# A router that reads its statistics per token, and a tail whose gate products take uncentred tiles

## The chip, the cores and the metric

The kernel runs on one core of one Trainium2 chip. The metric is the time of one execution in device microseconds (us). All arithmetic is in float32.

## The reference

Two transformer blocks over 256 tokens with 1,024 features. The first block (two layers of attention, gating, Fourier mixing and an MLP) and the first part of the second block (a linear recurrence beside gated linear attention) are not touched. What matters is the rest of the second block:

```
h = layer_norm(ALPHA * h + y @ w_out, ln1_g, ln1_b)
logits = h @ w_router + b_router
top_val, top_idx = top_k(logits, 4);  gates = softmax(top_val)
m = sum over the 4 chosen experts of gate * expert(h)      # 32 experts
    expert(x): hdn = x @ w_up + b_up; clipped gate and up halves;
               ((up + 1) * gate * sigmoid(1.702 * gate)) @ w_down + b_down
h = layer_norm(ALPHA * h + m, ln2_g, ln2_b)
h = h + sigmoid(h @ w_ple_gate + b_ple) * (p @ w_ple)
```

The layer norms take mean and variance over the 1,024 features of a token. ALPHA is 2 to the power 1/4.

## The kernel before, in words

Activations lie with features on partitions: eight tiles `k` of 128 features by 256 tokens (`XS`, `HN`, `YB`). Each engine runs an instruction list of its own, in program order, and they meet only at semaphores. Weights stream from HBM in chunks of 2 MB. SP issues all of these transfers from one queue into a ring of nine slots in SBUF, in a fixed order; from the tenth chunk on the transfer `i` waits until chunk `i - 8` has been used (`s_used`). The ninth slot (`SM1`, slot 7) holds the small weights of the side input until then, so its first load waits for `full(("pw", 7))`, the last product that reads them.

PSUM has eight banks. `F` is a planner of them at build time: `take` hands out the next bank of a pool and waits until its former content has been read (`s_free`), and `s_full` tells the reader that it is written.

**Ahead of the router.** Line 1074 makes the first half of `w_out_2` (tiles `z` 0 to 3), line 964 the second half. DVE adds them to the residual (line 2553). The mean over all features is a product with a matrix of ones, one for each tile, between the others (`joint_mean`, line 1062). DVE takes the mean off all eight tiles (2558), ACT squares them (1889), PE sums the squares by another product with ones (496), ACT and DVE make 1/sqrt, DVE scales (2561), ACT adds the bias (1896, tile `HN`). Then come the logits, sixteen products of 32 columns each (1096), and sixteen transposes (1106) that make `HTM`, tokens on partitions, from which the experts' tokens are gathered. `side(k)` (1050) is the product `p @ w_ple`, read into `PW` by ACT.

**The routing.** DVE takes the four best of each token, a mask (2584) and the gates (2590). PE makes each token's position within its expert by products with a triangle and with ones (1111 to 1114), turns the gates (1119) and gathers (1142) the tokens of the first experts: a product of `HTM` with a selection matrix. Ahead of the positions stands a wait for three small loads that SP issues between the weights (`iota`, `tri` and `b_up_rows`, lines 2922, 2923 and 2930).

```
pe.wait_ge(s_sm3, 48)      # iota, tri, b_up_rows
pe.wait_ge(s_msk, 1)
```

**The experts.** 32 experts in order, each with four chunks of `w_up` (line 1279) and two of `w_down` (1316), for up to 64 tokens; an expert with up to 96 takes a "broad" branch with extra products. The gathering for the next expert stands within the expert before. Their outputs are accumulated in four PSUM banks (`accap`). A third, dense branch is there for experts with still more tokens and does not run on these inputs.

**The tail.** DVE adds the scaled `HN` to the accumulated tiles (2732), PE takes the mean (1404), DVE takes it off (2736), ACT multiplies with `ln2_g` into `ZG` with a 257th column for the bias (1978), PE makes eight products of `w_ple_gate` with `ZG` (1416), each behind the other, with a one-column product for `b_ple` (1417). Meanwhile the squares are summed (1980, 2741, 1422), and DVE makes `r`, 1/sqrt of the variance (2746 to 2751). A loop over the eight tiles then makes the normalized tile (2758), the read-out of the gate (2760), ACT's sigmoid (1989), and the last product and sum (2767, 2768). SP writes the output in three parts.

## Time and profile before

| what | before |
|---|---|
| median of 3 runs | 2329.14 us (2327.41 to 2331.44) |
| the profiled execution, its own time | 2326.71 us |
| its span, first to last instruction | 2324.9 us |
| busy PE / DVE / ACT / POOL | 2224.5 / 772.2 / 463.1 / 154.1 us |
| mean granted clock of TensorE | 0.994 of full speed |
| data moved | 601.15 MB, mean 259 GB/s |
| last chain by engine | PE 77%, DMA 19%, DVE 2%, ACT 1% |

The span is what the rows of the trace are laid out in; the profiled execution's own time is 1.8 us longer. Times of rows count from the span's start. "PE" rows are matmuls and "PEld" rows the loads of their stationary operand, which run beside them. A float32 product is recorded as two instructions, a transpose as one. "SPq" rows are transfers being issued, not transfers under way. A time in brackets is the engine's idle time ahead of the row, with what ended it.

### The profile page before, as it was taken

To read this page: it belongs to the slowest core of one execution; us is meant where nothing else is said; L and a number is where in the kernel's file an instruction comes from. 1 tells how busy PE (TensorE), PEld (TensorE's weight loads), DVE (VectorE), ACT (ScalarE), POOL (GpSimd) and SP (SyncE) were. 2 spreads that over 40 slices of the span, in tenths; PEclk is the share of its full clock that TensorE was granted. 3 is DMA by queue.
4 is the path that set the end of the run, shared out by engine and by line. 5 is a ranking of instruction groups with operands and counts; after the bars stand their busy time and mean duration, and the time that the engine had idled before them with its cause. 6 is when DMAs were issued, how large, how long until landed. Compare 5 with 4: busy or idle time off the path is not lost.

```text
span 2324.9 us, 27569 instructions
## 1 busy us (share of the span) xinstructions
PE 2224.5 (96%) x11292; PEld 1453.6 (63%) x11292; DVE 772.2 (33%) x1789; ACT 463.1 (20%) x1056; POOL 154.1 (7%) x162
## 2 busy tenths in 40 slices
PE   6999999999999999999999999999999899989998
PEld 4777888888887688887688853333333333333336
DVE  2245554578525420004665322121211111111114
ACT  3255411100024542002543210000000000000003
POOL 1000211144301000000000000000000000000000
PEclk9999999999999999999999999999999999999999
DMA  9722212134215534434323768999999999999993
GB/s 401 298 104 109 109 73 109 73 119 171 109 73 192 207 149 162 160 145 176 145 109 139 293 257 337 427 428 427 428 427 428 427 427 428 426 428 427 428 428 141
DMA packets 44263, 601.15 MB, mean 259 GB/s; under 512 B 4704, under 2 KB 7520, under 8 KB 7904
## 3 DMA queue, kind: packets, MB, share of 16 engines
q1 hardware_dynamic: 43696, 595.40, 63.0%
q10 hardware_dynamic: 432, 3.87, 0.4%
q8 instruction: 95, 1.56, 0.3%
q14 instruction: 40, 0.33, 0.0%
HBM read 598.20 MB, written 1.05 MB: 258 GB/s over the span
## 4 chain that ended last, share of the span: by engine, by line
PE 77%; DMA 19%; DVE 2%; ACT 1%; issue 0%; POOL 0%; SPq 0%; POOLq 0%; PEldq 0%; DVEq 0%; ACTq 0%
DMA RG<-in_w_up 13%; PE PS L1279 9%; PE PS L964 8%; PE PS L709 7%; PE PS L1316 6%; PE PS L744 6%; PE PS L693 5%; DMA BIG<-in_w_up 5%; PE PS L796 5%; PE PS L542 3%; PE PS L657 3%; PE PS L782 2%; PE PS L1142 2%; PE PS L1175 2%; PE PS L481 2%; PE PS L1416 1%
## 5 line engine op out<-in xcount | busy, mean ns | idle before, releaser
L2636 DVE TENSOR_SCALAR STAT<-PS 128x256 f32<-128x256 f32 x64 | 27.2, 425 | 704.1 <-PE PS L1279 683.6
L1279 PE MATMUL PS<-RG,XS 128*64 128x512 f32 x864 | 194.8, 597 | 16.5 <-DMA RG<-in_w_up 16.5
L1279 PE MATMUL PS<-BIG,XS 128*64 128x512 f32 x848 | 189.4, 595 | 18.8 <-DMA BIG<-in_w_up 18.8
L1465 ACT ACTIVATE BIG<-PS 128x256 f32<-128x256 f32 (+2 forms) x197 | 82.0, 431 | 441.6 <-PE PS L709 138.9
L1279 PEld LDWEIGHTS PS<-BIG,XS 128*64 128x64 f32 x848 | 58.5, 137 | 141.9 <-issue 103.0
L1279 PEld LDWEIGHTS PS<-RG,XS 128*64 128x64 f32 x864 | 58.5, 136 | 139.3 <-issue 106.3
L1925 ACT ACTIVATE STAT<-STAT 128x256 f32<-128x256 f32 x64 | 26.6, 416 | 587.9 <-DVE STAT L2636 587.9
L2045 DVE TENSOR_SCALAR HOLD<-PS 128x256 f32<-128x256 f32 x27 | 11.4, 423 | 380.5 <-PE PS L517 277.9
L964 PE MATMUL PS<-XS,RG 128*128 128x256 f32 x576 | 130.5, 384 | 5.0 <-DVE XS L2079 4.1
L964 PEld LDWEIGHTS PS<-XS,RG 128*128 128x128 f32 x576 | 110.0, 193 | 21.5 <-issue 6.9
L1316 PE MATMUL PS<-BIG,CAT 128*64 128x512 f32 x528 | 119.4, 598 | 0.8 <-DVE CAT L2662 0.8
L2797 POOL TENSOR_TENSOR HN<-HN 128x256 f32<-128x256 f32 x84 | 63.1, 751 | 628.6 <-ACT HN L1493 205.3
L693 PE MATMUL PS<-HN,RG 128*128 128x256 f32 x448 | 97.6, 380 | 0.5 <-ACT HN L1514 0.5
L693 PEld LDWEIGHTS PS<-HN,RG 128*128 128x128 f32 x448 | 85.2, 190 | 12.3 <-issue 0.9
L796 PE MATMUL PS<-BIG,RG 128*128 128x256 f32 x384 | 83.4, 379 | 0.0
L796 PEld LDWEIGHTS PS<-BIG,RG 128*128 128x128 f32 x384 | 73.1, 190 | 9.8
L1316 PEld LDWEIGHTS PS<-BIG,CAT 128*64 128x64 f32 x528 | 35.2, 136 | 68.8 <-issue 62.2
L1142 PE MATMUL PS<-CAT,XS 128*128 128x256 f32 x280 | 67.1, 384 | 2.6 <-DVE HOLD L2648 2.3
L1175 PEld LDWEIGHTS PS<-STAT,CAT 64*128 64x128 f32 x512 | 47.0, 186 | 30.5 <-issue 26.4
L542 PE MATMUL PS<-HN,RG 128*128 128x256 f32 x288 | 65.6, 382 | 0.0
L1933 ACT ACTIVATE CAT<-PS 128x512 f32<-128x512 f32 x32 | 19.1, 597 | 232.7 <-PE PS L1316 220.6
L1175 PE MATMUL PS<-STAT,CAT 64*128 64x256 f32 x512 | 63.9, 389 | 0.8 <-ACT CAT L1933 0.8
(432 smaller groups left out, 3574.2 us busy)
## 6 DMA issues: line engine op xcount, KB each, us to landing
RG<-in_w_up SPq DMA_DIRECT2D x54, 2048.0 KB, 38.7
BIG<-in_w_up SPq DMA_DIRECT2D x53, 2048.0 KB, 38.8
BIG<-in_w_down SPq DMA_DIRECT2D x33, 2048.0 KB, 40.2
RG<-in_w_ff SPq DMA_DIRECT2D x23, 2048.0 KB, 7.6
RG<-in_w_ada SPq DMA_DIRECT2D x19, 2048.0 KB, 9.8
RG<-in_w_in SPq DMA_DIRECT2D x18, 2048.0 KB, 8.3
EXT<-in_w_down SPq DMA_DIRECT2D x11, 2048.0 KB, 40.3
SM<-in_w_up SPq DMA_DIRECT2D x11, 2048.0 KB, 40.3
```

What stands on the lines that cost most here:

```text
L542: m = pe.matmul(banks[b][:, 0:256], w[:, k, c0:c0 + 128], N[:, k, :], start=k == 0, stop=k == 7)
L657: m = pe.matmul(banks[b][:, 0:256], w[:, k, 128 * (n % 4):128 * (n % 4) + 128], own(CAT, s)[:, k, :], start=i == 0, stop=i == 7)
L693: m = pe.matmul(banks[b][:, 0:256], w[:, k, 128 * n:128 * n + 128], own(HN, s)[:, k, :], start=k == 0, stop=k == 7)
L709: m = pe.matmul(banks[b][:, 0:256], w[:, k, :], a[:, k, :], start=not first and k == 0, stop=k == 3, skip_group_check=True)
L744: return pe.matmul(banks[b[j]][:, 256 * half:256 * half + 256], w, a, start=first and half == 0, stop=last, skip_group_check=True)
L796: m = pe.matmul(banks[b][:, 0:256], w[:, k, :], own(FFH, s)[:, k, :], start=k == 0, stop=k == 31)
L964: m = pe.matmul(banks[b][:, 0:256], w[:, k, 128 * n:128 * n + 128], src[:, k, 0:256], start=k == 0, stop=k == 7)
L1142: m = pe.matmul(banks[b][:, 256 * i:256 * i + 256], HTM[:, tt, 256 * j + 128 * i:256 * j + 128 * i + 128], SEL[:, tt, :], start=tt == 0, s ...
L1175: m = pe.matmul(accap(4 * h + j), YV[rows, 128 * j:128 * j + 128], SCT[rows, :], start=False, stop=ex == NEXP - 1, skip_group_check=True)
L1279: i = pe.matmul(banks[b][64 * h:64 * h + 64, :], XG[:, 4 * (c % 2) + kk, 64 * r:64 * r + 64], w[:, kk, 512 * h:512 * h + 512], start=False ...
L1316: m = pe.matmul(banks[b][64 * h:64 * h + 64, :], AVT[:, i:i + 64], w[:, kk, 512 * h:512 * h + 512], start=c + kk == 0, stop=c == 1 and kk ...
L1465: i = act.activation(dst, banks[b][rows, part], fn)
```

## The change

There are two independent parts.

**Router.** The tiles are no longer centred or normalized before they are transposed. Each product multiplies a raw tile of `XS` with a matrix of 160 columns: the identity (128) and the router's weights times `ln1_g` (32). So a product gives the transposed tile and its part of the logits. With tokens on partitions, DVE takes mean and variance of a token by `bn_stats` and `bn_aggr`, sums the partial logits, corrects them by the mean and the scale of the token, and ACT writes `HTM` normalized with a scale and a bias per partition. The gain and bias of the layer norm are put in when XG is read out. The 160-column matrices and the column sums of the weights are made by DVE in `router_weights`, within the last group of the stage before. Two of the eight side products stand behind the positions now. `HN`, which the tail needs, is made by two transposes in each of the experts 12 to 19 (`h1_tile`).

**Tail.** `ZG` is begun while the last expert runs (`gate_begun`), and finished by one DVE operation for each tile from the accumulated sums, without the mean taken off. The gate products run on it, with two more columns for gain and bias. The mean comes from a sum of the eight tiles on POOL and one product with ones, the variance as mean of squares less square of the mean. The mean is taken off when a tile is read out, which takes DVE more operations for a tile.

```diff
+            def upright(g, tt):
+                b = take(("t", g, tt))
+                for i, k in enumerate(TILES[g]):
+                    if tt == 0:
+                        read_out(("z", k))
+                    m = pe.matmul(banks[b][:, 160 * i:160 * i + 160], XS[:, k, tt * 128:tt * 128 + 128], RTK[k], start=True, stop=True)
+                m.then_inc(s_full[b], 1)
...
+            b = take(("cs",))
+            pe.wait_ge(s_rt, 1)
+            pe.matmul(banks[b][:, 0:64], ONE1, GBS, start=True, stop=True).then_inc(s_full[b], 1)
             for n in range(4):
                 lin2("z", "w_out_2", 1, n, YB)
-                for k in ((0, 1), (2, 3), (4,), (5,))[n]:
-                    joint_mean(k)
-            joint_mean(6)
-            side(0)
-            side(1)
-            joint_mean(7)
-            side(2)
-            side(3)
-            mean(("ln1",), range(8), SIDE, ones)
-            for k in range(4, 8):
+            F.pool, F.turn = [0, 1, 2, 3, 4, 5], 0
+            for g in range(3):
+                for tt in range(2):
+                    upright(g, tt)
+            F.pool, F.turn = [6, 7, 0, 1, 2, 3], 0
+            for k in range(6):
                 side(k)
-            F.pool, F.turn = [0, 1, 2, 3], 0
-            b = take(("lg",))
-            for tt in range(2):
-                for k in range(8):
-                    if tt == 0:
-                        pe.wait_ge(s_h1, k + 1)
-                    m = pe.matmul(banks[b][:, tt * 32:tt * 32 + 32], HN[:, k, tt * 128:tt * 128 + 128], s2("w_router", 8, 32)[:, k, :],
-                                  start=k == 0, stop=k == 7)
...
+            pos_bank = take(("pos",))
             pe.wait_ge(s_sm3, 48)
             pe.wait_ge(s_msk, 1)
...
+            side(6)
+            side(7)
+            b = take(("gt",))
             pe.wait_ge(s_gts, 1)
...
+                if 12 <= ex < 20:
+                    b = take(("hn", ex - 12))
+                    h1_tile(b, ex - 12).then_inc(s_full[b], 1)
```

ACT, in the router and for the gathered tokens:

```diff
+            act.wait_ge(s_norm, 1)
+            for g in range(3):
+                n = len(TILES[g])
+                for tt in range(2):
+                    b = full(("t", g, tt))
+                    act.activation(HTM[:, tt, 384 * g:384 * g + 128 * n].rearrange("p (k d) -> p k d", k=n),
+                                   banks[b][:, 0:160 * n].rearrange("p (k c) -> p k c", k=n)[:, :, 0:128],
+                                   ACT.Identity, scale=RS[:, tt:tt + 1], bias=NMR[:, tt:tt + 1]).then_inc(s_free[b], 1)
+                for k in range(2 * g, 2 * g + 2):
+                    evac(PW[:, k, :], ("pw", k))
             act.wait_ge(s_rmx, 1)
             for tt in range(2):
                 act.activation(TM[:, tt, :], LGT[:, tt, :], ACT.Exp, bias=c4b[:, tt, 2:3]).then_inc(s_rex, 1)
...
             def gathered(key, j):
-                evac(XS_[:, 2048 + 512 * j:2560 + 512 * j], ("xg",) + key, part=slice(0, 512))
+                b = full(("xg",) + key)
+                for i in range(2):
+                    k = 2 * j + i
+                    m = act.activation(XG[:, k, :], banks[b][:, 256 * i:256 * i + 256], ACT.Identity,
+                                       scale=s2("ln1_g")[:, k:k + 1], bias=s2("ln1_b")[:, k:k + 1])
+                m.then_inc(s_free[b], 1)
```

DVE in the tail, and POOL:

```diff
+            dve.wait_ge(s_zg, 1)
+            for k in range(8):
+                dve.scalar_tensor_tensor(ZG[:, k, 0:256], accap(k), s2("ln2_g")[:, k:k + 1], ZG[:, k, 0:256], ALU.mult, ALU.add).then_inc(s_zg, 1)
             for k in range(8):
                 dve.scalar_tensor_tensor(XS[:, k, 0:256], HN[:, k, 0:256], AL, accap(k), ALU.mult, ALU.add).then_inc(s_zz, 1)
-            b, n, m = FZ.at["mu",]
-            dve.wait_ge(s_zfull[b], m)
-            for k in range(8):
-                dve.tensor_tensor(XS[:, k, 0:256], XS[:, k, 0:256], banks[b][:, 0:256], ALU.subtract).then_inc(s_zzc, 1)
...
+            step(dve.tensor_copy(MU, banks[b][:, 0:256]))
+            step(dve.tensor_tensor(tm, MU, MU, ALU.mult))
+            step(dve.tensor_tensor(v, banks[b][:, 256:512], tm, ALU.subtract))
+            dve.tensor_scalar(v, v, 0.0, 1e-5, ALU.max, ALU.add).then_inc(s_zfree[b], 1)
...
             def gate(k):
                 b, n, m = FZ.at["e", k]
-                dve.tensor_tensor(XS[:, k, 0:256], ZG[:, k, 0:256], r, ALU.mult).then_inc(s_zn2, 1)
+                step(dve.scalar_tensor_tensor(XS[:, k, 0:256], MU, s2("ln2_g")[:, k:k + 1], ZG[:, k, 0:256], ALU.mult, ALU.subtract))
+                dve.tensor_tensor(XS[:, k, 0:256], XS[:, k, 0:256], r, ALU.mult).then_inc(s_zn2, 1)
                 dve.wait_ge(s_zfull[b], m)
-                dve.tensor_tensor(EV[:, k, :], banks[b][:, 0:257], STAT[:, 0:257], ALU.mult).then_inc(s_zfree[b], 1)
+                step(dve.tensor_tensor(SC[:, k, :], banks[b][:, 256:258], ZB[:, k, :], ALU.add))
+                dve.scalar_tensor_tensor(EV[:, k, :], MU, SC[:, k, 0:1], banks[b][:, 0:256], ALU.mult, ALU.subtract).then_inc(s_zfree[b], 1)
+                dve.wait_ge(s_zfree[b], n)
+                dve.tensor_tensor(EV[:, k, :], EV[:, k, :], r, ALU.mult).then_inc(s_zev, 1)
...
+            for k in range(1, 8):
+                pool.wait_ge(s_zz, k + 1)
+                if k > 1:
+                    pool.wait_ge(s_zadd, k - 1)
+                a = HOLD[:, 0:256] if k > 1 else XS[:, 0, 0:256]
+                pool.tensor_tensor(HOLD[:, 0:256], a, XS[:, k, 0:256], ALU.add).then_inc(s_zadd, 1)
```

`step` counts the instruction on a semaphore of DVE's own and waits for it, so the next one starts behind its end. In the broad branch `XG2` is made by a product and a sum where a copy stood.

## Rows read from the trace of the kernel before

**Rows 1.** The chain that ended last, 1490 to 2325 us: start, duration, what.

```profile
2228.50 38.77 DMA RG<-in_w_up
```

**Rows 2.** Stretches of 20 us: length, busy by engine, PEclk, DMA share, GB/s.

```profile
1340.00:1360.00 20.00, 19.70 (x112) 12.83 (x112) 3.65 (x16) 5.45 (x10) 0.00 (x0) 0.84 0.13 37
...
2220.00:2240.00 20.00, 17.61 (x92) 6.13 (x90) 1.61 (x4) 1.01 (x2) 0.00 (x0) 1.00 1.01 427
```

**Rows 3.** Timeline, 1296 to 1357 us: start, duration, engine, line.

```profile
1296.24 1.38 SPq L2892 DMA_DIRECT2D BIG<-in_w_up  x3
...
1302.67 16.30 SPq L2892 DMA_DIRECT2D RG<-in_w_up  x2
...
1327.77 3.63 PE L1050 MATMUL PS<-SM 128*128 128x256 f32 x16
...
1332.36 5.82 PE L1096 MATMUL PS<-SM,HN 128*128 128x32 f32 x32 [0.96 <-ACT HN L1896]
...
1340.41 0.23 DVE L2584 TENSOR_TENSOR MISC<-MISC 128x64 f32<-128x64 f32 x1
...
1341.22 0.55 PEld L1111 LDWEIGHTS PS<-MISC,HOLD 128*128 128x128 f32 x2
...
1343.12 1.08 PE L1119 MATMUL PS<-MODT,MISC 128*32 128x128 f32 x16
...
1344.50 6.33 PE L1142 MATMUL PS<-CAT,XS 128*128 128x256 f32 x24 [0.30 <-DVE CAT L2697]
...
1356.55 0.33 SPq L2892 DMA_DIRECT2D RG<-in_w_up  x1
```

**Rows 4.** The source line that loads `b_up_rows`, with its time to landing.

```profile
L2930 SPq DMA_DIRECT2D CAT<-in_b_up_rows x1: 721/721/721, 1319.0 to 1319.0; - x1
...
DMA to landing us min/median/max: 16.6/16.6/16.6
```

**Rows 5.** Groups of ACT and POOL by form: count, busy us, mean ns of one.

```profile
L1465 ACT ACTIVATE HN<-PS 128x256 f32<-128x256 f32 x8 | 3.0, 381 | 31.9 <-PE PS L1050 31.7
...
L2836 POOL TENSOR_TENSOR RG<-RG 128x512 f32<-128x512 f32 x20 | 35.5, 1773 | 139.9 <-DVE CAT L2175 139.9
L2850 POOL TENSOR_TENSOR HN<-BIG 128x256 f32<-128x256 f32 x32 | 30.4, 954 | 40.9 <-PE PS L744 40.9
```

**Rows 6.** Short stretches, columns as in rows 2; PEclk is third from the end.

```profile
1053.00:1056.00 3.00, 0.58 (x2) 0.50 (x2) 2.90 (x9) 0.00 (x0) 0.00 (x0) 0.50 1.02 437
...
1336.00:1336.50 0.50, 0.50 (x6) 0.50 (x5) 0.00 (x0) 0.00 (x0) 0.00 (x0) 0.61 0.84 360
...
1346.00:1346.50 0.50, 0.50 (x3) 0.41 (x2) 0.23 (x1) 0.00 (x0) 0.00 (x0) 0.65 0.00 0
```

**Rows 7.** Timeline of the tail, 2283 to 2322 us.

```profile
2283.69 2.74 DVE L2732 SCALAR_TENSOR_TENSOR XS<-HN,PS 128x256 f32<-128x256 f32 x8 [9.50 <-PEq L1387]
...
2289.16 3.72 PE L1416 MATMUL PS<-BIG 128*128 128x257 f32 x16 [1.21 <-ACT BIG L1978]
...
2297.34 0.42 DVE L2746 TENSOR_SCALAR HOLD<-PS 128x256 f32<-128x256 f32 x1 [1.70 <-PE PS L1422]
...
2301.41 0.42 DVE L2758 TENSOR_TENSOR XS<-BIG,STAT 128x256 f32<-128x256 f32 x1
...
2305.03 0.42 DVE L2758 TENSOR_TENSOR XS<-BIG,STAT 128x256 f32<-128x256 f32 x1
...
2305.70 0.42 DVE L2767 TENSOR_TENSOR CAT<-CAT,HN 128x256 f32<-128x256 f32 x1
...
2306.15 0.42 DVE L2768 TENSOR_TENSOR CAT<-CAT,HN 128x256 f32<-128x256 f32 x1
...
2306.50 0.42 DVE L2758 TENSOR_TENSOR XS<-BIG,STAT 128x256 f32<-128x256 f32 x1
...
2320.96 0.42 DVE L2768 TENSOR_TENSOR CAT<-CAT,HN 128x256 f32<-128x256 f32 x1
```

**Rows 8.** Timeline of POOL, 560 to 700 us: six dependent adds of 256 columns.

```profile
682.63 5.06 POOL L2797 TENSOR_TENSOR HN<-HN 128x256 f32<-128x256 f32 x6 [7.98 <-DVE XS L2079]
```

More of the change, by code:

```diff
@@ L1357, in dense @@
                     m.then_inc(s_used, 1)
-            for tt in range(2):
-                for half in range(2):
-                    read_out(("ht", tt, half))
+            for g in range(3):
+                for tt in range(2):
+                    read_out(("t", g, tt))
             pe.wait_ge(s_sel, 1)
@@ L1369, in _ @@
             pe.load(few[0], FLAG[0:1, 0:1])
+            for k in range(2, 8):
+                read_out(("pw", k))
             lower_biases()
@@ L1899, in _ @@
                 act.activation(TM[:, tt, :], LGT[:, tt, :], ACT.Exp, bias=c4b[:, tt, 2:3]).then_inc(s_rex, 1)
-            for tt in range(2):
-                for half in range(2):
-                    evac(HTM[:, tt, 512 * half:512 * half + 512], ("ht", tt, half), part=slice(0, 512))
+            for k in range(6, 8):
+                evac(PW[:, k, :], ("pw", k))
             evac(GTT, ("gt",))
@@ L2000, in _ @@
             with nc.body("act_dense", parent=fork, valid_engines=[mybir.EngineType.Activation]):
+                for k in range(8):
+                    b, n, m = FG.at["hn", k]
+                    act.wait_ge(s_dfull[b], m)
+                    h1_tile(b, k)
+                    act.wait_ge(s_h1, k + 1)
+                    act.sem_inc(s_dfree[b], 1)
                 for ex in range(NEXP):
@@ L2550, in _, with added @@
             joined(7)
[L2551 removed]
+            def added(k):
                 b = full(("z", k))
                 dve.scalar_tensor_tensor(XS[:, k, 0:256], XS[:, k, 0:256], AL, banks[b][:, 0:256], ALU.mult, ALU.add).then_inc(s_free[b], 1)
[L2554 to L2558 removed]
@@ L2559, in _ @@
-            r = rstd(("ln1",), 1e-5)
-            for k in range(8):
-                dve.scalar_tensor_tensor(XS[:, k, 0:256], XS[:, k, 0:256], s2("ln1_g")[:, k:k + 1], r, ALU.mult, ALU.mult).then_inc(s_zn, 1)
-            brt = s2("b_router").rearrange("p (o e) -> p o e", o=1).broadcast_to([128, 2, 32])
-            b = full(("lg",))
-            dve.tensor_tensor(LGT, banks[b][:, 0:64].rearrange("p (a e) -> p a e", a=2), brt, ALU.add).then_inc(s_free[b], 1)
-            freed(("lg",))
+            for k in range(4):
+                added(k)
@@ new lines, in _ @@
+            b = full(("cs",))
+            D.up(dve.tensor_copy(GBC2[:, 0:32], banks[b][:, 0:32]))
+            dve.tensor_tensor(GBC2[:, 32:64], banks[b][:, 32:64], s2("b_router"), ALU.add).then_inc(s_free[b], 1)
+            for k in range(4, 8):
+                added(k)
+            for g in range(3):
+                n = len(TILES[g])
+                for tt in range(2):
+                    b = full(("t", g, tt))
+                    t = banks[b][:, 0:160 * n].rearrange("p (k c) -> p k c", k=n)
+                    D.up(dve.bn_stats(BNS[:, tt, 6 * g:6 * g + 6], t[:, :, 0:128]))
+                    D.up(dve.tensor_reduce(LP[:, tt, g, :], t[:, :, 128:160].rearrange("p k e -> p e k"), AX.X, ALU.add))
@@ new lines, in _ @@
+            dve.wait_ge(s_dve, D.n)
+            for tt in range(2):
+                D.up(dve.bn_aggr(MV[:, tt, :], BNS[:, tt, :]))
+            dve.wait_ge(s_dve, D.n)
+            dve.tensor_scalar(VE, MV[:, :, 1], 1e-5, None, ALU.add).then_inc(s_var, 1)
+            per32 = [128, 2, 32]
+            step(dve.tensor_reduce(RAW, LP.rearrange("p a g e -> p a e g"), AX.X, ALU.add))
+            freed(("cs",))
+            step(dve.tensor_tensor(TMU, GBC2[:, 0:32].rearrange("p (o e) -> p o e", o=1).broadcast_to(per32),
+                                   MV[:, :, 0:1].broadcast_to(per32), ALU.mult))
@@ L2569, in _ @@
+            step(dve.tensor_tensor(RAW, RAW, rb, ALU.mult))
+            step(dve.tensor_tensor(LGT, RAW, GBC2[:, 32:64].rearrange("p (o e) -> p o e", o=1).broadcast_to(per32), ALU.add))
             for tt in range(2):
@@ L2784, in _ @@
                     dense(ex)
+                gate_begun()
                 dve.wait_ge(s_dact, 8 * NEXP)
```

195 lines of the change are left out of this document (111 added, 84 removed).

## The prediction

> **What bounds the kernel now.** I read the page first, then the chain of waits, then stretches of time, then the timeline round the two edited places. PE is busy almost everywhere, but in the second half a busy PE is not what sets the time. In the chain of the last 700 us nearly every second piece is a transfer of `w_up` of about 38.7 us [rows 1], and there the DMA engines move 427 GB/s with no gap [rows 2]. The experts' weights arrive as one gapless stream of 2 MB transfers, and the last expert ends a fixed time behind the last of them. So an edit inside the experts is free as long as PE keeps ahead of the stream, and a microsecond saved before the first expert is a whole microsecond of gain, because the stream stands still just there: between 1340 and 1360 the DMA share is 0.13 [rows 2]. All nine ring slots are filled by then and the next transfer leaves only when the first chunk has been used, at 1356.55 [rows 3]. After the stream comes a tail of some 40 us without DMA, in which each microsecond counts too. So there are two sums: by how much the first use of a chunk comes sooner, and by how much the tail changes.
>
> **Router: what is removed and added.** The change takes away eight running mean products, the centring, the product with the squares, and the logits, sixteen narrow products that ran 5.82 us at a slowed clock, and only then the transposes [rows 3]. It adds sixteen 128x160 products that transpose and give partial logits at once. A 128x256 product takes 0.43 us (3.63 us for 8) [rows 3]; by columns 0.27 us each, 4.3 us in all, at once behind the last product of `w_out_2`. DVE then has six `bn_stats` and six small reductions, about 0.75 us a pair (estimate between the 0.42 us of 256 columns and the 0.23 us of 64), and some ten dependent steps of about 0.25 us [rows 3]. The last `z` product now ends near 1316.9, two microseconds sooner than before (its mean products are gone; before, the issue of `in_b_up_rows` at 1319.0 marks it [rows 4]), so the logits are ready near 1325 and the mask near 1327, where before it was ready at 1340.6 [rows 3]. The gates need the exponentials, which now stand on ACT behind six transposed tiles and six read-outs of 0.38 us [rows 5]: near 1330. Taken alone that is 11.6 us sooner: gates at 1331.3, two PW products and the gate transposes behind them, gathers at 1332.9 for 1344.5.
>
> **What is late next.** Ahead of the position products PE waits for three small loads, and the edit leaves that wait in place. The third, `in_b_up_rows`, is issued when the last `z` is full and lands 16.6 us later, at 1335.6 [rows 4]. It is slow because it stands in SP's queue behind seven loads of 2 MB (five put in from 1296.2 on, two more from 1302.7 to the last `z`) [rows 3], 4.9 us each at 427 GB/s. Issuing it two microseconds sooner changes nothing: it lands when the seven have. Before, PE came to this wait at 1341.2 and found it over; now PE comes at about 1328 and stands for 7 us. Queued behind PE's wait are the positions, PW tiles 6 and 7, the gate transposes and the gathers; SP's ninth slot waits for PW tile 7 as well.
> [...]
>
> **The sum for the router.** From 1335.7: positions 1.9 us at half clock (1341.22 to 1343.12), then two PW tiles that formerly ran earlier (0.86 us each at full clock, 1.73 at half), then gate transposes 1.08 us at half, then the three gathers [rows 3]. The clock matters. In the stretch before, it stood at 0.50 through the narrow products and came back at 1346.3, 1.8 us into the gathers, which are wide [rows 6]. And in the 3 us from 1053 on, where PE was busy for 0.58 us, it stood at 0.50 too [rows 6]. With 7 us of idle now I take it as half when the positions start. If it stays so until 1346.3 as before: gathers start at 1342.2 and end at 1349.5 instead of 1350.8, a gain of 1.3 us. If it is full all along: start 1335.7 + 1.1 + 1.7 + 0.6 = 1339.1, end 1344.3, a gain of 6.5 us. The PW products are as wide as the gathers, behind which it came back, so I expect it back during or soon behind them: gathers at 1341 to 1342.2, ending at 1346.3 to 1347.8, a gain of 3.0 to 4.5. I take 3.5.
> [...]
>
> **What is covered.** The weights for the new products (some 3.4 us on DVE: 1000 copied columns, two products, reductions) are made near 1278; the next thing PE wants of DVE is `joined(5)` at 1288.7, which would then be done near 1285.5. The SM slot's load leaves near 1341 instead of 1331.43; it needs 5 us of an idle stretch of DMA that lasts until 1353 and its chunk is used near 1394. XG's read-out in two parts, 0.76 us for 0.60, is behind PE's bias products of 2.2 us. The broad expert's extra DVE step (0.46 us) ends near 1384, PE asks at 1387. The two transposes for each `h1` tile in experts 12 to 19 (0.3 us) fall where PE is busy for only 17.61 of 20 us [rows 2], over 3 us free in an expert of six transfers; uncovered, all eight would cost 2.5 us. `gate_begun` (some 3.5 us) falls into DVE's 9.5 us of idle time ahead of the tail [rows 7].
>
> **The tail.** Removed: the mean products and the centring ahead of the gate products, which start at 2284.3 instead of 2289.2 [rows 7], and eight tiny bias products; PE's own end would move from 2319.4 (2289.2 and 8 tiles of 3.7 us with the square's product) to about 2316.7. But `r` does not come sooner in proportion. DVE first makes ZG (2.74 us), then the sums z (2.74 us), so POOL starts at 2287.3. It makes seven dependent adds, for which six took 5.06 us [rows 8]: 0.9 us each, ended near 2294.2 with some disturbance. Then the two products (0.43 us each and 0.4 until DVE starts: 1.25 us), then the 4.07 us from 2297.34 to 2301.41 plus three more dependent steps of 0.46: `r` at about 2301.0, only 0.4 us sooner. From there DVE is the bound. Before, a tile cost it 4 operations, 1.47 us (2305.03 to 2306.50) [rows 7], and it waited for PE at the end. Now: two dependent and one free of 0.46, 0.46 and 0.34, a tiny one of 0.23, one of 0.34, and the old pair of 0.46 and 0.34: 2.63 us. Eight make 21.1 us: end at 2322.1 instead of 2321.4, 0.7 us later, though PE is done 5 us before. Bounds: adds of 0.85 us [rows 8] to 1.1 us (0.95 beside DVE's work [rows 5] and 0.15 between) and 0.1 us a tile give 1.1 sooner to 2.0 later.
> [...]
>
> **Sum.** 3.5 - 0.7 = 2.8 us less. The profiled execution took 2326.71 (span 2324.9 and 1.8 around it), so 2323.9; the median of the runs is 2.4 above it: 2329.1 becomes 2326.3. From the bounds: 7.6 less to 0.7 more, 2321.5 to 2329.8.
>
> **Rivals.**
> A, the small load does not hold PE (it lands as soon as it is issued earlier): 11.6 - 0.7, 2318.2. For it: nothing but that it is small. Against: rows 4. 0.13.
> B, the clock is full from the positions on or back at once: 6.5 - 0.7, 2323.3. Against: the half clock in the idle stretch of rows 6. 0.13.
> C, slower: POOL's serial sum in the tail. Its place is the mean's product, which PE and then DVE wait for. At the price of an add of 512 columns, 1.77 us [rows 5] and 0.15 between, seven take 13.4 instead of 6.3: 4.3 us slower in all, 2333.4. The kernel is slower from 1.3 us an add, by over 0.2% from 2.0. Against: 0.84 us in a chain [rows 8]. 0.08.
> D, nothing: the start is gained but the stream of weights ends as before, since it was not idle for that cause; only the tail's 0.7 is left, 2329.8. Against: the 0.13 share. 0.06.
> The forecast has 0.60. Within 0.2% (4.7 us), about what a measurement here can tell, lie the forecast and D, less what a low clock gives; over it A and B; slower a part of C. Faster 0.28, same 0.65, slower 0.07. The range is 2321.0 to 2330.5: the bounds, with a little towards C; A and most of C are left out.
>
> **What the profile would show.** Right: PE idle for some 7 us ending at the landing of `in_b_up_rows` near 1335.6; mask long ready; a granted clock of 0.5 behind it; gathers near 1341.5; the stream ending as much sooner as the first chunk's use; in the tail gate products from 2284.3 less the shift, `r` nearly where it was, DVE without gaps to the end at 2.6 us a tile. Wrong: no idle ahead of the positions (A), gathers near 1339 (B), a late mean product (C), a stream that ends at the old time (D), or e7 waited for by DVE, which would make the tail up to 3.6 us shorter.

## The result

Five runs of the changed kernel took 2338.81 us (2338.07 to 2342.25), beside 2328.46 us (2327.41 to 2331.44) for the kernel before: ratio 1.0052, 95% interval [1.0042, 1.0063]. It is about 12 us slower. The forecast was 2326.3 in a range of 2321.0 to 2330.5. The profiled execution took 2338.07, and its span is 2334.9 (2324.9 before). So 3.2 us of it lie outside the span, where 1.8 did before.

The profile after, in the order of the prediction. First the router: timeline of PE and SP's queue, 1324 to 1352 us, columns as in rows 3.

```profile
1324.02 3.73 PE L1070 MATMUL PS<-SM 128*128 128x256 f32 x16 [1.65 <-ACT XS L1908]
...
1335.07 0.60 PE L1109 MATMUL PS<-MISC,HOLD 128*128 128x32 f32 x2 [7.32 <-issue]
...
1336.77 3.37 PE L1070 MATMUL PS<-SM 128*128 128x256 f32 x8
1340.07 0.64 PE L1119 MATMUL PS<-MODT,MISC 128*32 128x128 f32 x16
1340.64 5.45 PE L1143 MATMUL PS<-CAT,XS 128*128 128x256 f32 x24
...
1348.11 2.37 PE L1280 MATMUL PS<-RG,XS 128*64 128x512 f32 x10
...
1351.81 0.33 SPq L2985 DMA_DIRECT2D RG<-in_w_up  x1
```

PE stands 7.32 us ahead of the position products and starts them at 1335.07, where the forecast had `b_up_rows` land. ("Issue" is the profile's word for a wait whose end it can't put down to anything; after_placed, below, names the load.) The gathers start at 1340.64 and the tenth transfer leaves at 1351.81 instead of 1356.55 [rows 3]: 4.7 us sooner, of which 0.4 was there ahead of the router. Up to here the forecast holds.

Then PE's timeline where the experts begin, 1370 to 1437 us.

```profile
1370.19 3.60 PE L1317 MATMUL PS<-EXT,CAT 128*64 128x512 f32 x16
1376.39 1.28 PE L1162 MATMUL PS<-CAT,MODT 32*64 32x512 f32 x8 [2.59 <-issue]
...
1407.80 3.68 PE L1143 MATMUL PS<-CAT,XS 128*128 128x256 f32 x8 [2.28 <-DVE HOLD L2715]
...
1424.65 1.15 PE L1244 MATMUL PS<-CAT,SM 32*128 32x256 f32 x16 [0.55 <-DVE SM L2731]
...
1431.65 1.98 PE L1162 MATMUL PS<-CAT,MODT 32*64 32x512 f32 x8 [5.85 <-issue]
1433.56 2.78 PE L1176 MATMUL PS<-STAT,CAT 64*128 64x256 f32 x16
1436.27 4.08 PE L1280 MATMUL PS<-BIG,XS 128*64 128x512 f32 x18
```

L1162 is the first product of an expert. PE waits 2.59 us at the entry to expert 1, which is the one that takes the broad body, and 5.85 us at the entry to expert 2, where it comes back to the narrow ones. The releaser is "issue": nothing that the profile shows ends these waits. Before, neither is there: expert 1's first product (L1161 in that kernel) followed at 1378.47 on one that ended at 1378.5, and expert 2's followed without a gap at 1424.55. The same places in the kernel before:

```profile
1374.93 3.60 PE L1316 MATMUL PS<-EXT,CAT 128*64 128x512 f32 x16
1378.47 1.09 PE L1161 MATMUL PS<-CAT,MODT 32*64 32x512 f32 x8
...
1408.30 1.99 PE L1142 MATMUL PS<-CAT,XS 128*128 128x256 f32 x8 [2.29 <-DVE HOLD L2648]
...
1424.55 1.09 PE L1161 MATMUL PS<-CAT,MODT 32*64 32x512 f32 x8
```

And L1162, L1176 and L1143 run slower than they did (1.98, 2.78 and 3.68 us for 1.09, 2.00 and 1.99). The stretches of the changed kernel say why; columns as in rows 2.

```profile
1333.00:1336.00 3.00, 0.93 (x5) 0.96 (x5) 0.00 (x0) 0.00 (x0) 0.00 (x0) 0.50 0.03 11
1336.00:1340.00 4.00, 4.00 (x13) 3.19 (x12) 1.31 (x6) 0.38 (x1) 0.00 (x0) 0.55 0.00 0
1340.50:1346.00 5.50, 5.50 (x32) 4.48 (x24) 0.12 (x1) 2.48 (x6) 0.00 (x0) 1.00 0.89 325
1376.00:1380.00 4.00, 3.61 (x26) 1.31 (x28) 0.40 (x1) 0.00 (x0) 0.00 (x0) 0.64 1.05 434
...
1424.00:1431.50 7.50, 1.25 (x20) 0.72 (x16) 1.22 (x4) 0.60 (x1) 0.00 (x0) 0.79 0.90 351
1431.60:1436.00 4.40, 4.35 (x24) 2.35 (x24) 0.00 (x0) 0.00 (x0) 0.00 (x0) 0.59 0.02 7
```

Behind both waits the granted clock is 0.64 and 0.59 (half speed for most of the stretch). The slow gather L1143 is another matter. It starts at 1407.80, 31 us behind the end of the first wait and ahead of the second, after full clock from 1390 to 1405, and follows a wait of 2.28 us for DVE that the kernel before has too; the granted clock in 1407.80 to 1411.50 is 0.54. It is not a consequence of the waits at the branches: small_apart, described below, has neither of them and still shows it.

```profile
1396.40 3.64 PE L1145 MATMUL PS<-CAT,XS 128*128 128x256 f32 x8 [2.29 <-DVE HOLD L2723]
```

Seven of the fourteen profiles show this gather slow (3.3 to 3.7 us) and seven at about 2.0, with the old and the new work in both groups. In 1431.60 to 1436.00 the DMA share is 0.02: the stream of weights, which the prediction took as gapless, stands still, since a transfer waits until PE has used what it replaces. In 1420 to 1440 its share is 0.52 where the kernel before had 0.87.

The tail begins 8.8 us later than before (2292.49 for 2283.69 [rows 7]), and takes 1.2 us longer. Timeline of the tail after.

```profile
2292.49 3.23 DVE L2816 SCALAR_TENSOR_TENSOR EXT<-PS,SM,EXT 128x256 f32<-128x256 f32 x8 [7.27 <-PEq L1399]
2293.11 7.21 PE L1424 MATMUL PS<-EXT,BIG 128*128 128x258 f32 x32 [0.86 <-DVE EXT L2816]
2295.63 2.73 DVE L2818 SCALAR_TENSOR_TENSOR XS<-HN,PS 128x256 f32<-128x256 f32 x8
...
2297.32 5.07 POOL L2980 TENSOR_TENSOR HOLD<-HOLD,XS 128x256 f32<-128x256 f32 x6
2298.28 5.32 DVE L2821 TENSOR_TENSOR XS<-XS 128x256 f32<-128x256 f32 x7
...
2302.45 0.70 PE L1429 MATMUL PS<-HOLD,MISC 128*128 128x256 f32 x2 [2.12 <-POOL HOLD L2980]
2303.65 0.70 PE L1431 MATMUL PS<-XS,MISC 128*128 128x256 f32 x2 [0.50 <-DVE XS L2821]
...
2309.77 0.48 DVE L2840 SCALAR_TENSOR_TENSOR XS<-HOLD,SM,EXT 128x256 f32<-128x256 f32 x1
...
2314.37 0.48 DVE L2840 SCALAR_TENSOR_TENSOR XS<-HOLD,SM,EXT 128x256 f32<-128x256 f32 x1
...
2317.06 0.48 DVE L2840 SCALAR_TENSOR_TENSOR XS<-HOLD,SM,EXT 128x256 f32<-128x256 f32 x1
...
2330.98 0.42 DVE L2854 TENSOR_TENSOR CAT<-CAT,HN 128x256 f32<-128x256 f32 x1
```

From DVE's first operation to its last it is 38.5 us for 37.3. A tile takes 2.69 us (2314.37 to 2317.06).

So the account of the profiled execution is: 0.4 sooner for no cause in the change, 4.3 sooner in the router, 13.5 lost between the first chunk and the tail (1348.11 to 2292.49 is 944.4 us; 1352.85 to 2283.69 was 930.8), 1.2 lost in the tail: 10.0 us of span, and 1.4 us more outside it. The 13.5 are nearly all found in PE's rows: 8.4 us of waits, 3.2 us of slower products behind them and 1.7 us of the slow gather. No step and no rival of the prediction has a term for them.

### The profile page after: what moved, and what is told of

Read it like the earlier page. It is cut to its first block, busy times and chain, and to the rows that moved or that the text cites. A ratio compares the mean times of both kernels' runs of the same rounds, so it can differ in the third digit from the quotient of the medians.

```text
span 2334.9 us, 27548 instructions
## 1 busy us (share of the span) xinstructions
PE 2218.6 (95%) x11232; PEld 1441.4 (62%) x11232; DVE 787.2 (34%) x1840; ACT 473.3 (20%) x1076; POOL 159.4 (7%) x169
## 3 DMA queue, kind: packets, MB, share of 16 engines
q8 instruction: 95, 1.56, 0.3%
## 4 chain that ended last, share of the span: by engine, by line
PE 74%; DMA 20%; DVE 4%; issue 1%; ACT 1%; SPq 0%; POOL 0%; DVEq 0%; POOLq 0%
DMA RG<-in_w_up 11%; PE PS L1280 9%; PE PS L984 8%; PE PS L729 7%; PE PS L1317 6%; PE PS L764 6%; PE PS L713 5%; DMA BIG<-in_w_up 5%; PE PS L816 5%; PE PS L677 3%; PE PS L562 3%; PE PS L802 2%; PE PS L1143 2%; DMA EXT<-in_w_up 2%; PE PS L1176 2%; PE PS L501 1%
## 5 line engine op out<-in xcount | busy, mean ns | idle before, releaser
L1143 PE MATMUL PS<-CAT,XS 128*128 128x256 f32 x280 | 67.9, 388 | 2.3 <-DVE HOLD L2715 2.3
L1176 PEld LDWEIGHTS PS<-STAT,CAT 64*128 64x128 f32 x512 | 47.9, 191 | 32.1 <-issue 27.6
L1176 PE MATMUL PS<-STAT,CAT 64*128 64x256 f32 x512 | 65.2, 395 | 0.8 <-ACT CAT L1954 0.8
```

The costliest lines, as they stand in the source:

```text
L1143: m = pe.matmul(banks[b][:, 256 * i:256 * i + 256], HTM[:, tt, 256 * j + 128 * i:256 * j + 128 * i + 128], SEL[:, tt, :], start=tt == 0, s ...
L1176: m = pe.matmul(accap(4 * h + j), YV[rows, 128 * j:128 * j + 128], SCT[rows, :], start=False, stop=ex == NEXP - 1, skip_group_check=True)
```

## The experiments

**What could make PE stand.** Theory P: its instructions have not been fetched. The page after names a DMA queue of instructions with 95 packets of 1.56 MB, 16.4 KB each. I take it for PE's, which has 22,464 of the 27,548 instructions on that page.

```profile
q8 instruction: 95, 1.56, 0.3%
```

Counted in the program (four instructions a product), the path that this input takes through the changed kernel has some 24,200 instructions of PE. That makes some 255 to a packet and 64 bytes for one, an estimate; I take 256, and after_256 below agrees. In the profile after, one such packet is moved in 1428 to 1429 and the next in 1431 to 1432, and PE resumes at 1431.65; in the kernel before, one came between 1417 and 1418, ahead of the branch back, and the next at 1427.5, behind it. The bodies of an expert lie apart: the narrow ones one behind the other, the broad ones behind the end of the program, and a branch leads to each and back. The change removes and adds products in the router and the bodies, so that every body lies elsewhere. By the same count, expert 2's entry moved from 100 to 237 instructions behind a multiple of 256, expert 1's broad body from 0 to 140. Theory W: the changed work makes PE stand, by its other order of banks, its waits or its timing against the stream.

All ratios below are to the kernel before on the same chip, with the 95% interval; "first chunk to tail" is the way from PE's first product with a chunk of `w_up` to DVE's first operation of the tail, 930.8 us in the kernel before.

**after_shifted, before_shifted, after_entry_only.** Nothing but the place of PE's code changes. The semaphore has no waiter, and this input never enters the broad body of expert 0.

```diff
         def _(pe):
+            for i in range(119):        # 137 in before_shifted, 0 in after_entry_only
+                pe.sem_inc(s_pad, 1)
...
                 with nc.body(f"pe_broad{ex}", parent=at, valid_engines=[mybir.EngineType.PE]):
+                    for i in range(253 if ex == 0 else 0):    # 3; 116
+                        pe.sem_inc(s_pad, 1)
                     expert(ex, True)
```

> Only PE's instruction addresses move: 119 semaphore increments of a semaphore nobody waits for stand at the start of PE's program, where it waits 11.9 us for its first weights, and 253 more in the broad body of expert 0, which this input never enters. The body of expert 2 (the target of the branch back from the broad body) and the broad body of expert 1 then lie, against the 16 KB packets of PE's instruction queue, where they lay before the change. Theory P (PE stands because its next instructions have not been fetched, and the place of the branch target against the packets decides it): the two issue waits of 2.6 and 5.9 us at experts 1 and 2 and the half clock behind them go, about 2326 us. Theory W (the changed work itself, its banks, waits and timing, makes PE stand): nothing changes, 2338.8 us, both waits there.

> The kernel before with no change of its work: 137 idle semaphore increments at the start of PE's program and 3 in the untaken broad body of expert 0 move its code to the place against the 16 KB packets that it has in the changed kernel. Theory P: an issue wait of some 2.6 us at the entry to expert 1 and some 5.9 us at the entry to expert 2 appear, with a half clock behind them, 8 to 13 us slower than before: 2337 to 2341 us. Theory W: no difference, 2328.5 us.

> The changed kernel with 116 idle increments in the untaken broad body of expert 0 alone: only the broad body of expert 1 moves, to where it stood before; the body of expert 2 stays. Theory P: the wait of 2.6 us at expert 1 goes, the one of 5.9 us at expert 2 stays; 2 to 5 us faster than the changed kernel, 2334 to 2337 us. Theory W: 2338.8 us, both waits there.

Measured: after_shifted 2332.17 us, 1.0021 [1.0011, 1.0030]; before_shifted 2341.92 us, 1.0061 [1.0048, 1.0075]; after_entry_only 2330.59 us, 1.0011 [1.0001, 1.0020]. In after_shifted both waits are gone, and first chunk to tail takes 930.8 us again, with nothing added in the router or in the experts. It is still not 2326, since the increments were not free: PE started at 19.13 instead of 11.66. In before_shifted, with the old work, the wait at expert 2 is there, and first chunk to tail takes 943.4 us:

```profile
1415.26 3.46 PE L1144 MATMUL PS<-CAT,XS 128*128 128x256 f32 x8 [2.29 <-DVE HOLD L2652]
...
1439.53 1.99 PE L1163 MATMUL PS<-CAT,MODT 32*64 32x512 f32 x8 [6.48 <-issue]
```

That decides against theory W for this wait. (Its ratio also holds a late start, at 21.88 us instead of 11.89.) But the wait at expert 1, which I expected too, is not there; and after_entry_only did the reverse of what I expected: its wait at expert 1 stays and the one at expert 2 is gone, though only the broad body was moved.

```profile
1376.57 1.17 PE L1162 MATMUL PS<-CAT,MODT 32*64 32x512 f32 x8 [2.75 <-issue]
```

So the wait on the way back goes with the place of the broad body that PE comes from, not with that of its target.

The packets of instructions agree with theory P at expert 2. In windows of half a microsecond, the five profiles with a wait at expert 2 (after, before_shifted, and narrow_only, after_256 and before_placed below) have their last packet 12 to 18 us ahead of the wait, one about 3 us into it, and one within 0.5 us of the product that ends it. In six without it (before, after_shifted, after_entry_only, and after_placed, small_apart and before_no_hint below) the last packet comes 7 to 9 us ahead of expert 2's first product and the next 3 to 4 us behind it. At expert 1 the packets do not tell the two groups apart.

**after_placed, router_alone, tail_alone, small_apart.** The idle instructions that move the code, the fillers, are made cheap: increments in the wait at the start, 12 narrow products in the wait ahead of the positions. In after_placed 253 increments stand in the broad body of expert 0, as in after_shifted; in the three others their number is set so that the bodies lie in the same places.

```diff
+            for i in range(71):
+                pe.sem_inc(s_pad, 1)
...
+            for i in range(12):
+                pe.matmul(banks[pos_bank][:, 0:32], ID2, ID2[:, 0:32], start=True, stop=True)
             pe.wait_ge(s_sm3, 48)
```

router_alone is after_placed with the tail of the kernel before. tail_alone is the kernel before with the changed tail, with none of the other fillers. small_apart gives the third small load its own semaphore (its 12 products stand ahead of `lower_biases`):

```diff
-            pe.wait_ge(s_sm3, 48)
+            pe.wait_ge(s_sm3, 32)
...
             def upper_biases(ex):
+                if ex == 0:
+                    pe.wait_ge(s_bur, 16)
...
-                    sp.dma_start(BUPR, A["b_up_rows"]).then_inc(s_sm3, 16)
+                    sp.dma_start(BUPR, A["b_up_rows"]).then_inc(s_bur, 16)
```

> The changed kernel's own work, with PE's code placed as before the change in a way that costs nothing: 71 idle increments in the 11.7 us that PE waits at its start (each took 0.15 us in the two shifted kernels, so they end by then), 12 narrow products into a bank not yet used in the 7 us wait ahead of the positions, and 252 increments in the untaken broad body of expert 0. Theory P (place of the code): neither issue wait at experts 1 and 2, the first chunk used 4 to 5 us sooner than in the kernel before and the tail 1.2 us longer: 3 to 5 us faster than before, 2323 to 2326 us, which is what my prediction's sum said of the work itself. Rival (the changed experts cost time of their own even without the waits: h1 tiles, the broad expert's extra step, a fuller stream): 2328 us or more, the gain gone by the last expert although no wait stands at experts 1 and 2.

> The changed router and experts with the tail of the kernel before, code placed as before by the same fillers. The router term alone: 4 to 5 us faster than before, 2323.5 to 2324.5 us; 1.2 us faster than after_placed if the tail's term is what the traces show. If the tail's term is nothing, equal to after_placed.

> The kernel before with the changed tail alone (the gate products' uncentred tiles, gate_begun, the sums on POOL, the read-out with the mean), the router untouched; PE's code up to the experts is unchanged and the broad bodies are put back in place with idle increments in the untaken one. By the traces 1.2 us slower than before, 2329.7 us; by my prediction's term 0.7 slower. Rival: the tail costs nothing when its stream ends as before, 2328.5 us.

> after_placed with the third small load, b_up_rows, on a semaphore of its own, for which only the first bias products of expert 0 wait; the position products wait for the two others. If it is this load that holds PE for 7 us ahead of the positions (my prediction's step), the positions start near 1328 instead of 1335, the first chunk is used near 1340 to 1342 instead of 1348, and the kernel is 6 to 8 us faster than after_placed, about 2318 us. If PE stands there for something else (the mask, instructions not fetched), the positions start near 1335 as before and the time is that of after_placed.

Measured: after_placed 2327.78 us, 1.0001 [0.9992, 1.0010]; router_alone 2324.97 us, 0.9992 [0.9983, 1.0001]; tail_alone 2327.13 us, 1.0001 [0.9992, 1.0010]; small_apart 2321.00 us, 0.9974 [0.9964, 0.9985].

after_placed has the changed kernel's work and neither wait; its experts start one behind the other.

```profile
1373.22 3.60 PE L1321 MATMUL PS<-EXT,CAT 128*64 128x512 f32 x16
1376.76 1.09 PE L1166 MATMUL PS<-CAT,MODT 32*64 32x512 f32 x8
...
1421.76 1.15 PE L1248 MATMUL PS<-CAT,SM 32*128 32x256 f32 x16 [0.55 <-DVE SM L2737]
1422.84 1.09 PE L1166 MATMUL PS<-CAT,MODT 32*64 32x512 f32 x8
```

From its first chunk (1351.14) to its tail (2281.90) it is 930.8 us, as in the kernel before: the edits in the experts cost nothing. It missed the gain of 3 to 5 us that I expected, by some 3. Its router began 1.3 us later than in the kernel before (profiled executions differ by as much there), and its small load landed at 1336.8 instead of 1335.1; from the first sum z to the first chunk it took 49.7 us, where the kernel before took 52.8, the changed one 48.4 and router_alone 50.0. Here the profile also names what ends PE's wait ahead of the positions:

```profile
1336.81 0.64 PE L1113 MATMUL PS<-MISC,HOLD 128*128 128x32 f32 x2 [4.72 <-DMA CAT<-in_b_up_rows]
```

All four of these kernels are free of both waits, but for 0.35 us at expert 1 in tail_alone. router_alone's gain of 1.9 us is less than the 4 to 5 that I expected, with an interval of 4.0 faster to 0.2 slower; tail_alone's interval (1.9 faster to 2.3 slower) takes in both the 0.7 and the 1.2 us.

small_apart settles what PE waits for ahead of the positions:

```profile
1327.45 0.30 PE L1111 MATMUL PS<-MISC,HOLD 128*128 128x32 f32 x2
...
1330.91 5.42 PE L1145 MATMUL PS<-CAT,XS 128*128 128x256 f32 x24
1336.17 2.76 PE L1387 MATMUL PS<-MODT 128*128 128x32 f32 x24
...
1340.95 1.51 PE L1284 MATMUL PS<-RG,XS 128*64 128x512 f32 x6
```

Positions at 1327.45, first chunk at 1340.95, as expected; and of that 2.76 us are the filler products, which here stand on the path.

**narrow_only, after_256, before_no_hint, best.** The fourth combination of places, one whole packet's shift, and branches without hints (the calls `mark_branch_hint_location` and `branch_hint`, as in the diff below).

narrow_only is after_placed with 137 increments in the broad body of expert 0 in place of its 253; after_256 has 72 increments, 46 narrow products and none in the broad body; best is small_apart with the tail of the kernel before. before_no_hint is the kernel before with

```diff
-                    hints[ex, "out"] = pe.mark_branch_hint_location()
-                    hints[ex + 1] = pe.mark_branch_hint_location(few[(ex + 1) % 2])
-                        jump.branch_hint(hints[ex])
-                    pe.br(f"pe_next{ex}").branch_hint(hints[ex, "out"])
+                    pe.br(f"pe_next{ex}")
```

> The fourth corner: the changed kernel with PE's narrow bodies placed as before the change (the same fillers as after_placed) and the broad body of expert 1 where the change put it. If the wait at expert 1 hangs on the place of the narrow bodies and the one at expert 2 on the place of the broad body, as the two kernels with one of them moved suggest: no issue wait at expert 1, one of about 6 us at expert 2, half clock behind it, 2336 to 2340 us. If either place alone is enough to cure both: neither wait, 2327 us.

> The changed kernel with all of PE's experts' code moved by 256 instructions, one packet of 16 KB, so that every body lies against the packets as in the changed kernel (72 increments at the start, 46 narrow products in the wait ahead of the positions). If only the place within a packet decides: both waits, 2.6 us at expert 1 and 5.9 at expert 2, 2338 to 2341 us. The shifted kernel before had the same addresses and only the second wait: if the absolute address decides as well, the wait at expert 1 is gone and that at expert 2 stays, 2333 to 2337 us.

> The kernel before without PE's branch hints (those of ACT and DVE stay), its bodies kept in place by 2 increments at the start and idle ones in the untaken broad body. If PE's waits are fetches of the branch target that come late, taking the hints away makes them appear in a kernel that had none: some 3 to 6 us at the entry to expert 1 and again at expert 2, 8 to 15 us slower, 2336 to 2342 us. If the waits have nothing to do with fetching, no difference, 2327 us.

> The version that the runs point to: the changed router with b_up_rows on its own semaphore, the tail of the kernel before, PE's code placed as before the change. small_apart was 2321.0 us and by the traces the old tail is 1.2 to 1.8 us shorter: 2319 to 2320 us, 0.3% faster than before. If the tail's term is nothing: 2321 us.

Measured: narrow_only 2334.29 us, 1.0041 [1.0027, 1.0055], with the second wait alone, as expected of two separate causes, though somewhat below the 2336 to 2340 us that I expected:

```profile
1427.04 1.98 PE L1166 MATMUL PS<-CAT,MODT 32*64 32x512 f32 x8 [5.96 <-issue]
```

after_256 2347.41 us, 1.0095 [1.0079, 1.0110]: both waits (2.44 and 6.09 us), so for this work the place within a packet decides. Its 46 products weren't covered: the first chunk was used at 1358.57, 7 us behind after_placed. before_no_hint 2329.21 us, 1.0015 [1.0006, 1.0024]: a wait at expert 1, none at expert 2.

```profile
1372.23 3.60 PE L1318 MATMUL PS<-EXT,CAT 128*64 128x512 f32 x16
1378.27 1.09 PE L1163 MATMUL PS<-CAT,MODT 32*64 32x512 f32 x8 [2.43 <-issue]
```

Without the hint PE waits 2.43 us on the way into the broad body, the size of the wait there in the three changed kernels that have it (2.59, 2.75, 2.44). On the way back there is no wait as long as the broad body lies well; no run has both a missing hint and the other place. I had expected 8 us or more. best 2318.82 us, 0.9967 [0.9956, 0.9978], 0.3% faster than the kernel before, as expected.

**before_placed.** The mirror of after_placed: `before_shifted` with 73 increments and 16 narrow products for its 137.

> The mirror of after_placed, at no cost of its own: the kernel before, with its own work, and PE's code placed against the packets exactly as the change places it (73 increments in the first wait, 16 narrow products in the 3 us that PE waits ahead of the positions, 3 increments in the untaken broad body). Theory P: the wait of about 6 us at expert 2 and half clock behind it, 7 to 10 us slower than before; with the wait of 2.4 us at expert 1 as well, 10 to 14 us slower, 2337 to 2340 us, the whole of what the changed kernel lost. If the wait at expert 1 stays away, as in before_shifted, the lead that the changed router has, and not the place alone, makes that first wait, 2334 to 2337 us. Theory W: 2327 us.

Measured: 2342.26 us, 1.0075 [1.0061, 1.0088], more than I expected. The filler products took 3.90 us, at a granted clock of 0.93 (1341.47 to 1345.30), and were not covered (first chunk at 1357.39, 4.5 us late). First chunk to tail took 940.1 us, 9.2 more than before, with the second wait, slower products behind it and the slow gather. The profile is of the fastest execution (2340.55); the median is 1.7 us above it. The first wait is again absent.

```profile
1379.47 3.60 PE L1320 MATMUL PS<-EXT,CAT 128*64 128x512 f32 x16
1383.01 1.09 PE L1165 MATMUL PS<-CAT,MODT 32*64 32x512 f32 x8
...
1436.80 1.98 PE L1165 MATMUL PS<-CAT,MODT 32*64 32x512 f32 x8 [5.96 <-issue]
```

**The four corners**, with the changed kernel's work in all of them (us from the ratios, at 2327 us):

| narrow bodies | broad bodies | waits at experts 1, 2 | ratio | us |
|---|---|---|---|---|
| as changed | as changed | 2.59, 5.85 | 1.0052 | +12.1 |
| as changed | as before | 2.75, none | 1.0011 | +2.6 |
| as before | as changed | none, 5.96 | 1.0041 | +9.5 |
| as before | as before | none, none | 1.0001 | +0.2 |

The sizes add up: 2.4 for the place of the narrow bodies, 9.3 for that of the broad ones, 0.2 for all that the change does as work. Each is known to some 2 to 4 us only, so by the times alone the 9.3 is clear of the noise and the 2.4 is not; that the first wait comes and goes with the place of the narrow bodies is shown by the traces. The 2.4 may hold other things too: the two profiles with the narrow bodies "as changed" both have the slow gather (1.7 us), the two others don't.

## Why the prediction was wrong

**The step that failed is "What is covered", with the sentence that it rests on, that "an edit inside the experts is free as long as PE keeps ahead of the stream".** It costed each added operation and put the place of the code at nothing, without a reason. PE did not keep ahead: it stood at two branches, for 8.4 us, then ran at a granted clock of 0.64 and 0.59, and the stream behind the second wait stood still (a DMA share of 0.02); first chunk to tail took 13.5 us more. Moving the code alone takes all of it away (after_shifted and after_placed, 930.8 us), and moving it alone puts most of it into the kernel before (before_placed 9.2 us, before_shifted 12.5, with about 1.6 of slow gather in each), though only the second of the two waits. Not one of the rivals had a mechanism at the experts; the slower one was priced at 0.08 for another cause.

**The wait ahead of the positions: right.** Forecast: PE comes near 1328, stands for 7 us, released near 1335.6 by `b_up_rows`. Seen: 7.32 us, ended at 1335.07; after_placed's profile names that load, and small_apart starts at 1327.45 once it is taken out of the wait. The load was issued 2.3 us sooner than before (1316.69 for 1319.01 [rows 4]) and took 18.3 us to land for 16.6, so it came only 0.6 us sooner; `iota` and `tri`, issued ahead of the seven loads, take 2.0 and 1.9 us in the kernel before. Rival A is ruled out. With the changed order its price was large: small_apart is 0.27% faster than after_placed in spite of 2.76 us of fillers on the path.

**The router's term: right in mechanism, sized too large.** Forecast 3.5 us (1.3 to 6.5); the profiled execution gives 4.3, after_placed 3.1 (52.8 less 49.7), and router_alone, by its times, 1.9 with an interval up to 4.0. The traces carry less than they seem to, since the old router is no steady base. before_no_hint does the same work there in 50.2 us from the first sum `z` to the first chunk, for 52.8 in the kernel before, with the clock at full from the positions on:

```profile
1341.34 0.64 PE L1121 MATMUL PS<-MODT,MISC 128*32 128x128 f32 x16
1342.72 5.42 PE L1144 MATMUL PS<-CAT,XS 128*128 128x256 f32 x24 [0.73 <-DVE CAT L2699]
```

The kernel before took 1.08 and 6.33 us for these two [rows 3]. The prediction took its half clock as given and let only the changed kernel gain by an earlier one. The changed router, with `b_up_rows` in its wait and its fillers covered, took 48.3 to 50.0 us in six profiles. It gains 2.8 to 4.5 us against 52.8, and 0.2 to 1.9 against 50.2. Logits at 1323.7, mask at 1325.9 and gates at 1329.7 stood at 1325, 1327 and 1330 in the forecast. The clock was at half through positions and PW tiles (0.50 and 0.55 in the rows above) and full in the gathers of the profile after, which the forecast had between its two bounds (in after_placed they took 5.88 us for 5.45); rival B would have needed it full from 1335 on. The tenth transfer went 4.7 us sooner.

**The tail's term: mis-sized by 0.5 to 1.1 us.** Forecast 0.7 later, seen 1.2 in the profiled execution and 1.8 in those of tail_alone and after_placed, where the last product ahead of `r` took 1.22 us for 0.70. The times of tail_alone can't tell these apart. In the profile after, `r` was ready 17.3 us after the first operation, as forecast (17.72 before). A tile took 2.69 us instead of 2.63. POOL's adds took 5.07 us for six, the 0.84 each of [rows 8], so rival C fell. But PE's second product waited not for POOL but for DVE: its seven adds of squares took 5.32 us beside POOL's, where they took 3.19 in the kernel before:

```profile
2292.45 3.19 DVE L2741 TENSOR_TENSOR XS<-XS 128x256 f32<-128x256 f32 x7 [1.60 <-ACT XS L1980]
```

The prediction weighed that neighbourhood for POOL's adds alone (0.9 us each for the 0.84 of rows 8, which no run shows). Here it was DVE that paid: with the changed tail its seven adds took 5.32 us each time (in the profile after, after_placed, tail_alone and small_apart), with the old tail, where POOL has no adds, 3.18 in router_alone and 3.19 in best. The last of the seven, begun at 2303.17 behind POOL's end at 2302.39, took 0.42 us. By what the two hinder each other no trace here shows.

**The edits in the experts as work: right.** First chunk to tail took 930.8 us in after_placed, in after_shifted and in the kernel before. The `h1` tiles, the broad body's extra operation and `gate_begun` are covered, and rival D (a stream that ends as before) is excluded: in after_placed and router_alone, where PE's waits are gone, the stream ends about as much sooner as it starts (the first chunk 1.7 us sooner in both, the last two loads, of `w_ple_gate`, issued from 2239.75 and 2240.28 on, 1.9 and 1.4 us sooner than in the kernel before). In small_apart and best, which have the slow gather but no wait, first chunk to tail took 3.1 and 1.5 us more.

**The sum.** The prediction's 2.8 us less is for the work; after_placed measures that work as 0.2 more, with an interval of 1.9 less to 2.3 more. So even with the code in place the gain would have been at most 1.9 us, and the forecast a microsecond or more too good. Beside the router's and the tail's terms, a third was put at nothing: the prediction kept 1.8 us around the span, and in all executions of the seven kernels with both parts of the change it is 2.7 to 3.3 us (1.8 to 1.9 in router_alone, 2.1 to 2.2 in tail_alone). What these microseconds are no trace here shows.

**What stays open.** Why the hint does not help at expert 1 in the changed kernel (a wait of 2.59 us with it; in the kernel before, no wait with it and 2.43 us without). The changed work has the first wait in all three kernels where the narrow bodies lie 137 instructions further within a packet (and in none of the others); the old work, with the same place, has it in neither of two. That the waits are fetches of instructions is inferred: from their moving with the code, from the packets of instructions that are moved while PE stands (which of them it wants isn't told; only at expert 2 do they separate the kernels with a wait from those without), and from the same wait without the hint. The profile names no releaser. Open too is what brings the clock down in the gather of expert 1 in half of the profiles.

## What to carry to other kernels

Where a program branches between bodies that lie apart, an edit anywhere ahead of them moves them, and a wait of PE with "issue" behind a branch, absent in one kernel and present in the other, is a reason to shift the code before judging the edit: two such waits outweighed here all that the change did. The word "issue" alone is no proof, since the wait for `b_up_rows` bore it too. Nor is one profile a measure of a microsecond or two: the same work took 50.2 us in one and 52.8 in another. In the forecast, add a rival for it with the price of the longest such wait plus the half clock and the gap in the stream behind it (in narrow_only 8.0 us in all for a wait of 5.96). And where an edit makes an engine early, look at what the next wait bundles: giving one slow load (18.3 us to landing) its own semaphore was worth more than the whole of the change.

## What was not expected of the hardware

- PE's waits at a branch: 2.4 to 2.8 us into the broad body, 5.9 to 6.5 us on the way back, the latter by where the body that it leaves lies within 16.4 KB, in spite of the hint.
- What a wait costs beyond itself: the second one, 5.96 us in narrow_only, made the way from the first chunk to the tail 8.0 us longer (1349.31 to 2288.07 for 930.8 us). In the changed kernel L1162 and L1176 took 1.98 and 2.78 us for 1.09 and 2.00 behind the second wait.
- The gather in expert 1 (four products, eight records) took 2.0 us in seven profiles and 3.3 to 3.7 us in seven, behind the same wait of 2.3 us for DVE and with a granted clock of 0.54 in the changed kernel.
- Seven dependent adds on DVE took 5.32 us beside adds on POOL, 3.19 us without them; the median of one was 832 ns:

```profile
L2821 DVE TENSOR_TENSOR XS<-XS x7: 425/832/931, 2298.3 to 2303.2; 128x256 f32<-128x256 f32 x7
```

- An increment of a semaphore on PE that does nothing else takes 0.15 us: 18 more of them started PE 2.75 us later (21.88 for 19.13).
